# Two 64-token choices in one slot, sums in alternating halves of PSUM, and norm weights spread by TensorE

### Which function is being tuned?

```python
def ffn_residual(h, norm_w_l, w_q, sk1, sk2, u_emb, v_emb):
    y = peer_ffn(rms_norm(h, norm_w_l)...)
    return h + y
...
        eid = jnp.take_along_axis(cid, si, axis=-1)              # 8 heads x 16 choices for each token
        gate = jax.nn.softmax(sv, axis=-1)
        hval = jnp.einsum('thkd,td->thk', u_emb[eid], xb)
        coef = gate * jax.nn.gelu(hval, approximate=False)
        return jnp.einsum('thk,thkd->td', coef, v_emb[eid])
...
    y_prompt = rms_norm(hp, final_norm_w)
```

### Which lines change?

A prompt slot now holds two choices of 64 tokens: `column` maps a slot to its column of choices, tokens 0 to 63 in even slots and 64 to 127 in odd ones, with the first four heads' choices on the lower 64 partitions and the last four heads' on the upper. The key matching writes its scores in that layout. The normed tokens are therefore copied twice for each tile, each half to both halves of the partitions (`xp`), by four DMAs. The diagonal is 128 x 64, and the sums of even and odd slots go to the lower and upper half of PSUM's partitions, in the order j, then slot. The weights of the two norms are no longer loaded as broadcast rows for each tile, but spread by TensorE from columns into a bank of PSUM. The normed tokens have one buffer in place of two, the output goes out from `ykeep`, and the rotation has two scratch rows in place of four. The cost model is given the new steps and 1.0 in place of 1.75 for a slot's sums.

```diff
+    def column(t, s):
+        return HALF * (s % 2) + s // 2 if t < TILES else s
...
             def sums(t, k):
-                W = P if t < TILES else NS
-                for s in range(PAIR * k, PAIR * k + PAIR):
-                    n = SLOTS * t + s
-                    pe.wait_ge(diag_ready, n + 1)
-                    for j in range(2):
-                        mm = nc.tensor.matmul(yacc[0:W, 512 * j:512 * (j + 1)], diag[:, n % 4, 0:W],
+                W = HALF if t < TILES else NS
+                n0 = SLOTS * t + PAIR * k
+                pe.wait_ge(diag_ready, n0 + PAIR)
+                for j in range(2):
+                    for n in range(n0, n0 + PAIR):
+                        p0 = HALF * (n % 2) if t < TILES else 0
+                        mm = nc.tensor.matmul(yacc[p0:p0 + W, 512 * j:512 * (j + 1)], diag[:, n % 4, 0:W],
                                               ring[:, n % RING, D + 512 * j:D + 512 * (j + 1)],
                                               start=False, stop=False, skip_group_check=True)
-                    mm.then_inc(row_used, 1)
+                        if j:
+                            mm.then_inc(row_used, 1)
...
             def match_keys(t, n):
...
-                    for h in (2 * n, 2 * n + 1):
-                        mm = nc.tensor.matmul(b[0:R, (h % 2) * 256:(h % 2 + 1) * 256], mixT[:, h, 0:R], keysT[:, :],
-                                              start=True, stop=True)
+                    for i in (2 * n, 2 * n + 1):
+                        g, hh = i // 4, i % 4
+                        for q in range(2):
+                            mm = nc.tensor.matmul(b[HALF * q:HALF * (q + 1), (i % 2) * 256:(i % 2 + 1) * 256],
+                                                  mixT[:, 4 * q + hh, HALF * g:HALF * (g + 1)], keysT[:, :], start=True, stop=True)
...
+            def weight_rows(t, what, c0):
+                for j in range(2):
+                    b = claim((what, t, j))
+                    for k in range(4):
+                        col = colw[:, c0 + 4 * j + k:c0 + 4 * j + k + 1]
+                        mm = nc.tensor.matmul(b[:, k * P:(k + 1) * P], col.broadcast_to((P, P)), ident, start=True, stop=True)
+                    fill(mm, (what, t, j))
...
+                elif what == "pack":
+                    copied(sp, ("wffn", t, 1))
+                    if t:
+                        sp.wait_ge(hval_ready, SLOTS * t // PAIR)
+                    if t < TILES:
+                        for g in range(2):
+                            for q in range(2):
+                                sp.dma_start(xp[HALF * q:HALF * (q + 1), g, :], xn[HALF * g:HALF * (g + 1), :]).then_inc(packed, 16)
...
             def norm(t, part):
...
-                V.scalar_tensor_tensor(xn[0:R, t % 2, :], h1[0:R, :], tiny[0:R, 2:3], nw[0:R, :], ALU.mult, ALU.mult).then_inc(xn_ready, 1)
+                if t:
+                    dve.wait_ge(packed, 64 * t)
+                for j in range(2):
+                    b = filled(dve, ("wffn", t, j))
+                    c = slice(512 * j, 512 * (j + 1))
+                    release(V.scalar_tensor_tensor(xn[0:R, c], h1[0:R, c], tiny[0:R, 2:3], b[0:R, :], ALU.mult, ALU.mult), ("wffn", t, j))
...
             def unit(t, k):
-                if t == SAMPLE and k == 0:
-                    dve.wait_ge(packed, 16 * 3)
+                if k == 0:
+                    dve.wait_ge(packed, 64 * (t + 1))
...
-                    ins = V.tensor_tensor_reduce(u, u, xn[:, t % 2, :], 1.0, 0.0, ALU.mult, ALU.add, hv[:, n % RING:n % RING + 1])
+                    ins = V.tensor_tensor_reduce(u, u, xp[:, s % 2 if t < TILES else 0, :], 1.0, 0.0, ALU.mult, ALU.add, hv[:, n % RING:n % RING + 1])
...
-            clock["P"] = start + PAIR * 1.75
+            clock["P"] = start + PAIR * (1.0 if t < TILES else 1.75)
```

More of the change, by code:

```diff
@@ L58 @@
 BLK = 16
+HALF = P // 2
 SL = PAST + NS
@@ L89, in constants @@
     ms, qs, ks = decay(NS, True)
-    main = np.zeros((P, 280), f)
+    main = np.zeros((P, 344), f)
     main[:, 0:128] = np.eye(P)
@@ L97, in constants @@
     main[:, 278] = np.arange(P) >= HD
+    main[:, 280:344] = np.arange(P)[:, None] % HALF == np.arange(HALF)[None, :]
     dec = np.concatenate([md.reshape(P, -1), qd.reshape(P, -1)], 1)
@@ L168, in claims @@
         names.append(("keys", t, part))
+    elif what == "wrow":
+        names += [("wffn", t, j) for j in range(2)]
+    elif what == "frow":
+        names += [("wfin", t, j) for j in range(2)]
     return names
@@ L188, in freed_later @@
         return ("smasked", TILES, name[1:])
+    if kind == "wffn":
+        return ("norm", name[1], 0)
+    if kind == "wfin":
+        return ("finish", name[1], 0)
     return None
@@ L295, in back_steps @@
     for j in range(CHUNKS):
+        if j == CHUNKS - 1:
+            steps.append(Step("wrow", t, 0, "P", 2.0))
         steps.append(Step("out", t, j, "P", 1.8, 1 if j in (0, 4) else 0, 0.4))
@@ L389, in make_schedule @@
     chosen, keyed, mixed, seeded, finished, kept = {}, {}, {}, {}, {}, {}
+    normed, packed, rowed = {}, {}, {}
     weighed, summed = {}, {}
@@ L401, in arrival @@
             free = max(free, summed.get(n, 0.0) + LATENCY)
-        return max(free, rows_at) + PAIR * ROW
+        return max(free, rows_at, packed[t] - PAIR * ROW) + PAIR * ROW
     def heads():
@@ L410, in heads, with blocked @@
             yield "project", project
+    def blocked(entry):
+        names = (claimed + claims(*entry))[max(len(claimed) - 4, 0):]
+        return any(freed_later(name) not in listed and freed_later(name) for name in names[:-4])
     def candidates():
@@ L416, in candidates @@
             ready = stream.ready()
-            names = (claimed + claims(*e.entry))[max(len(claimed) - 4, 0):]
-            if any(freed_later(name) not in listed and freed_later(name) for name in names[:-4]):
+            if blocked(e.entry):
                 continue
@@ L432, in candidates @@
             yield e.on, ready, stream.due[stream.at], kind
+        t = len(packed)
+        if t in normed and dot == (t, 0):
+            yield "", 0.0, 0.0, "pack"
         t, k = dot
-        if t in chosen and projected:
+        if t in chosen and t in packed and projected:
             at = arrival(t, k)
@@ L444, in candidates @@
         if t in kept and (t + 1 in seeded or t == TILES):
-            yield "D", kept[t], -1e8, "finish"
+            if t in rowed:
+                yield "D", rowed[t], -1e8, "finish"
+            elif not blocked(("frow", t, 0)):
+                yield "P", kept[t] - 2.0, -1e8, "frow"
     while len(finished) <= TILES:
@@ L472, in make_schedule @@
                 mixed[t] = end
+            if what == "norm":
+                normed[t] = end
             if stream.head() is None and kind == "project":
@@ L479, in make_schedule @@
                 back += 1
+        elif kind == "pack":
+            t = len(packed)
+            s.append(("pack", t, 0))
+            packed[t] = max(normed[t], clock["D"]) + 4.5
+        elif kind == "frow":
+            t = len(rowed)
+            s.append(("frow", t, 0))
+            claimed += claims("frow", t, 0)
+            clock["P"] = start + 2.0
+            rowed[t] = clock["P"] + 0.3
         elif kind == "unit":
@@ L503, in make_schedule @@
             s.append(("finish", t, 0))
+            listed.add(s[-1])
             clock["D"] = finished[t] = start + 5.0
@@ L508, in build @@
 def build(nc, x_p, x_s, cache_k, cache_v, cache_ik, state_in, pages, w_in, w_out, w_q, sk, uv,
-          cols, wffn, wfin, c_rope, c_main, c_dec, c_s32, c_s128, c_fold,
+          cols, c_rope, c_main, c_dec, c_s32, c_s128, c_fold,
           y_p, y_s, k_p, v_p, ik_p, st_p, k_s, v_s, ik_s, st_s):
@@ L523, in build @@
     turned_no = {n[1:]: k for k, n in enumerate(n for n in short if n[0] == "pT")}
-    norm_no = {e: k + 1 for k, e in enumerate(e[0:2] for e in schedule if e[0] in ("resid", "finish"))}
+    def column(t, s):
+        return HALF * (s % 2) + s // 2 if t < TILES else s
     def rows(t):
@@ L544, in build @@
         weights = sb("weights", [P, 128 * 256])
-        main = sb("main", [P, 280])
+        main = sb("main", [P, 344])
         dec = sb("dec", [P, 1024])
-        nw = sb("nw", [P, D])
         keysT = sb("keysT", [P, 256])
@@ L554, in build @@
         h1 = sb("h1", [P, D])
-        xn = sb("xn", [P, 2, D])
+        xn = sb("xn", [P, D])
+        xp = sb("xp", [P, 2, D])
         eid = sb("eid", [P, 2, SLOTS], I32)
         gate = sb("gate", [P, 2, PH, PK])
-        diag = sb("diag", [P, 4, P])
-        colw = sb("colw", [P, 12])
+        diag = sb("diag", [P, 4, HALF])
+        rt = sb("rt", [P, 2, P])
+        colw = sb("colw", [P, 28])
         tiny = sb("tiny", [P, 64])
@@ L576, in build @@
         hc = [weights[:, 31248 + 256 * i:31248 + 256 * (i + 1)] for i in range(HCS)]
-        rt = diag
         wq_sb = weights[:, 0:8192].rearrange("p (k n) -> p k n", k=KC)
@@ L595, in build @@
```

(74 more changed lines are left out.)

### What did one profiled run look like?

One profiled execution on the slowest core, in us unless ns is written; L12 is line 12 of the kernel. 1 busy time (PEld: TensorE's weight loads), 2 busy tenths in 40 slices (PEclk: granted clock), 3 DMA queues, 4 the chain that ended last, 5 costly groups with the idle time before them and its releaser, 6 DMA issues.

```text
span 3638.6 us, 34869 instructions
## 1 busy us (share of the span) xinstructions
PE 3151.5 (87%) x10559; PEld 1700.6 (47%) x10559; DVE 2630.1 (72%) x6430; ACT 1264.1 (35%) x3630; POOL 1250.0 (34%) x1084
## 2 busy tenths in 40 slices
PE   8999996887898789888987899789877869897976
PEld 7878784442354335434543454345433424343421
DVE  5237455869668888889888978998856998443655
ACT  3222112542444326432642264227232323332322
POOL 0000002444344434443454344344332333342442
PEclk9999998999999999999999999999989989998999
DMA  5432326999999999999999999999998788999998
GB/s 197 178 104 73 103 69 282 380 422 421 415 417 421 418 387 419 421 413 392 421 414 383 386 385 421 364 377 405 377 391 312 278 312 327 418 381 364 399 422 342
DMA packets 200523, 1256.38 MB, mean 345 GB/s; under 512 B 25488, under 2 KB 41008, under 8 KB 58608
## 3 DMA queue, kind: packets, MB, share of 16 engines
q0 software_dynamic: 155520, 1128.34, 76.2%
q1 hardware_dynamic: 44816, 125.82, 9.5%
HBM read 1232.69 MB, written 20.72 MB: 344 GB/s over the span
## 4 chain that ended last, share of the span: by engine, by line
PE 46%; DVE 26%; DMA 21%; ACT 4%; issue 2%; POOL 1%; SPq 0%; ACTq 0%; POOLq 0%; DVEq 0%
PE yacc L1099 22%; DMA weights<-in_uv,eid 20%; PE bank L917 11%; DVE weights L1577 10%; DVE kv L1440 5%; DVE tiny L1439 5%; PE bank L1062 3%; PE bank L1036 1%; PE bank L988 1%; PE bank L1012 1%; DVE weights L1284 1%; POOL weights L1924 1%; ACT diag L1844 1%; PE bank L1003 1%; PE bank L1078 1%
## 5 line engine op out<-in xcount | busy, mean ns | idle before, releaser
L1099 PE MATMUL yacc<-weights,diag 128*128 128x512 f32 (+1 forms) x4224 | 1999.6, 622 | 350.1 <-ACT diag L1844 349.2
L1924 POOL DMA_INDIRECT weights<-in_uv,eid x1056 | 1222.1, 1157 | 2242.3 <-PE yacc L1099 1603.1
L1577 DVE CUSTOM_DVE_ANT_0 weights<-weights,xn 128x1024 f32<-128x1024 f32 x1056 | 1272.5, 1224 | 678.5 <-DMA weights<-in_uv,eid 666.1
L1099 PEld LDWEIGHTS yacc<-weights,diag 128*128 128x128 f32 (+1 forms) x4224 | 797.4, 195 | 1437.4 <-issue 895.8
L1834 ACT ACTIVATE gl<-hv 128x2 f32<-128x2 f32 x528 | 107.3, 203 | 1619.4 <-DVE hv L1577 1618.4
L917 PE MATMUL bank<-weights 128*128 128x256 f32 (+2 forms) x1792 | 389.5, 377 | 0.0
L1844 ACT ACTIVATE diag<-main,coef 128x128 f32<-128x128 f32 x1024 | 356.3, 394 | 31.7 <-PE yacc L1099 15.2
L917 PEld LDWEIGHTS bank<-weights 128*128 128x128 f32 (+1 forms) x1792 | 316.1, 184 | 64.2 <-issue 8.6
L1837 ACT ACTIVATE coef<-gl,gate 128x1 f32<-128x1 f32 x1056 | 253.3, 287 | 17.3
L1439 DVE MAX8 tiny<-kv 128x8 f32<-128x384 f32 (+6 forms) x224 | 244.9, 1093 | 2.5
L1440 DVE MATCH_REPLACE8 kv<-tiny,kv 128x384 f32<-128x384 f32 (+6 forms) x224 | 241.6, 1079 | 0.0
(11 more groups left out here) (245 smaller groups left out, 2210.2 us busy)
## 6 DMA issues: line engine op xcount, KB each, us to landing
weights<-in_w_out SPq DMA_DIRECT2D x72, 512.0 KB, 8.5
weights<-in_w_in SPq DMA_DIRECT2D x26, 1024.0 KB, 5.0
weights<-in_uv,eid POOLq DMA_INDIRECT x1056, 11.5
Hb<-h_scratch SPq DMA_DIRECT2D x7, 1700.0 KB, 10.6
h_scratch<-weights SPq DMA_DIRECT2D x91, 128.0 KB, 1.7
nw<-in_wffn SPq DMA_DIRECT2D x9, 512.0 KB, 8.1
nw<-in_wfin SPq DMA_DIRECT2D x9, 512.0 KB, 14.5
weights<-in_x_p SPq DMA_DIRECT2D x8, 512.0 KB, 3.7
```

The lines of the kernel that those rows point to most:

```text
L1099: mm = nc.tensor.matmul(yacc[0:W, 512 * j:512 * (j + 1)], diag[:, n % 4, 0:W], ring[:, n % RING, D + 512 * j:D + 512 * (j + 1)], start=Fal ...
L1577: ins = V.tensor_tensor_reduce(u, u, xn[:, t % 2, :], 1.0, 0.0, ALU.mult, ALU.add, hv[:, n % RING:n % RING + 1])
L1924: pool.indirect_dma_start(dst, None, table, bass.IndirectOffsetOnAxis(ap=ids, axis=0)).then_inc(s, 16)
```

### How fast was the old version?

| | before |
|---|---|
| median of 3 runs (lowest to highest) | 3645.42 us (3643.37 to 3648.16) |
| span of the profiled execution | 3638.6 us |
| TensorE matmul busy | 3151.5 us, 87% |
| VectorE busy | 2630.1 us, 72% |
| ScalarE busy | 1264.1 us, 35% |
| DMA, mean over the span | 345 GB/s, 1256.38 MB |
| of it the gather of expert rows | 1128.34 MB |
| chain that ended last, by engine | PE 46%, DVE 26%, DMA 21% |

### What was expected?

After the projections the gather of expert rows, at 421 or 422 GB/s, was taken as the bound wherever nothing else holds the kernel up. Gains of 35 and 80 us less 10 us for waits made 105 us: 3540 us, range 3460 to 3620.

### Faster or slower?

The edit cost 1.8% of the run time.

| | before | after |
|---|---|---|
| median (lowest to highest) | 3646.79 us (3643.37 to 3648.16, 4 runs) | 3711.84 us (3698.07 to 3712.31, 4 runs) |
| span of the profiled execution | 3638.6 us | 3695.9 us |
| TensorE matmul busy | 3151.5 us | 2647.9 us |
| VectorE busy | 2630.1 us | 2638.8 us |
| mean granted TensorE clock | 0.954 of 2.4 GHz | 0.845 |

The ratio of after to before is 1.0176, with a 95% interval of 1.0157 to 1.0194: the kernel became about 65 us slower, though TensorE has 504 us less to do. The profiled execution took 3698.07 us and is the shortest of the four; the other three lie between 3711.66 and 3712.31 us.

The account below looks back on a forecast made before the run.

Parts of the forecast that it names:

- the gain from a freer TensorE: DMA below its ceiling: 115 us gained, 35 from 2730 to 3094 us and 80 where TensorE is busy 85 to 89%.
- The wait at a tile's first slot: Tile starts: copies start after VectorE's last slot, a 512 KB load lands in 14.5 us; charged 10 us in all.
- eight ring places at 2.5 us: Tile starts: the ring's eight slots cover 20 us of gathering, so the wait for copies costs little.
- The way to slower that the prediction named: Eight tile starts stop VectorE some 15 us each and the gather too: 120 us, ending at 3665 us; slower 0.10.
- The sums overlap: TensorE's sums: neighbouring matmuls in different halves overlap, 0.9 to 1.0 us a slot from 1.9, some 800 us less work.
- the spreading of the norm weights: TensorE's norm stages: spreading the norm weights costs about 2 us, 18 times.
- the 235 us: Eighth to fortieth slices: about 235 us is all that relief of an engine can give unless bytes fall.
- The ceiling of 421 GB/s: After the projections: the gather of expert rows reaches 421 or 422 GB/s again and again and does not pass it.

### Why was the prediction wrong?

The prediction was 3540 us, a gain of 105 us; the kernel took 3711.84 us where it took 3646.79 before, a loss of 65 us (ratio 1.0176). The loss comes from VectorE's stop at each tile start, where the tokens' copies are waited for. With that wait taken away, and half of the copies' bytes, the kernel took 3638.74 us, a ratio of 0.9998 to before. The forecast itself missed by 172 us, in two terms of its sum: some 55 us in the wait, charged with 10 us, and some 115 us in the gain from a freer TensorE, which came to nothing on balance. Its steps:

- **The wait at a tile's first slot, charged with 10 us in all: this step failed, and it is what made the kernel slower.** The normed tokens are copied into a block that the dot products of the tile before still read, so the copies can only start when VectorE has done that tile's last slot, and the next slot waits for them. The prediction held that eight ring places at 2.5 us cover 20 us of gathering. The trace shows 126.5 us between the last dot product of a tile and the first of the next, over eight starts, against 17.0 us before; 105.7 us of them VectorE waited. The cover failed in three ways. The stop is longer than the copy: from the last dot product to the next gather that a freed ring place allows, 25 us passed at the second start. Less than a ring's gathering was left: in these 25 us the gathers moved 5.95 MB, under six places' worth. And beside the copies the DMA engines, busy all the time, moved 276 GB/s in place of 421; then, with no gather left, they stood for about 5 us. The way to slower that the prediction named, eight stops of some 15 us that stop the gather too, was the mechanism; the standing was sized right as 120 us, of which about 65 us reached the end, and slower was given 1 chance in 10. The Trainium skill, "DMA: Bandwidth & Descriptors", section "Rules for kernel authors", says to issue a DMA early and to wait on it late. This case does the reverse, copies issued as late as they can be and waited on at once, and its waits of up to 18.1 us agree with the rule. The Trainium skill, "DMA: Bandwidth & Descriptors", section "Queues, rings and completion order", says that a DMA engine takes turns between the queues that have work. Here the copies had 15.9% of the DMA engines' time in the 25 us around a start, and the gathers 83.1%: both were served, and the trace shows no more of the turns than that.
- **The sums overlap, 0.9 to 1.0 us a slot: right at the full clock, too low for the whole run.** A pair takes 1.94 us at the granted full clock of 2.4 GHz; with both slots put into one half it took 3.65 us. The Trainium skill, "TensorEngine Tiling (Array Packing)", section "Theoretical Speedup", gives up to 2x for a small dimension of 64. The trace agrees, with 3.65 / 1.94 = 1.88. Over the run a slot took 1.29 us on average, and the sums fell by 638 us, not by 800. One reason is in the trace: in a stretch after 4.7 us of idle time the granted clock was 0.50, 1.2 GHz, and the pair took 3.68 us, as long as a pair of full-width sums before (3.60 to 3.70 us). TensorE's mean clock fell from 0.954 to 0.845. Its other work rose by 134 us, 38 of them the spreading of the norm weights, which was forecast at 36; so its work fell by 504 us in all.
- **115 us of gain from a freer TensorE: this step failed too, and it is the larger miss.** The prediction counted as gain 115 of the 235 us that it found for the DMA staying under its ceiling of 421 GB/s. With the wait gone, the kernel only drew level with the one before. Without the overlap, and with a list laid out for sums that don't overlap, that same kernel was at 1.0121. So the overlap and the list that counts on it are worth 1.2%, about 45 us, and they pay for another 45 us that the rest of the change costs and that the prediction did not charge. About 17 us of these lie ahead of the first slot, which comes at 594 us in place of 577; TensorE is busy 94% of that stage before the change, and the added matmuls and waits of the norms fall into it. The remaining 27 us or so are spread over the tiles' slots. Candidates are the wait for both diagonals of a pair, which gives a ring place back later, and the added TensorE work (3218.0 us busy without the overlap, 3151.5 before); they were not told apart.
- **The ceiling of 421 GB/s: right, and it holds the early tiles.** Without the wait, the second tile took 341 us at 417 GB/s against 342 us at 418 before: nothing is to be had there. Later tiles gained 12, 10 and 10 us (the fourth, fifth and seventh) and the sixth lost 8.

The sum as the runs have it, in ratios: the rest of the change +1.2%, the overlap with its list -1.2%, the wait at the tile starts with half of the copies' bytes +1.8%.

A lower clock was the strongest rival for the loss, and fell: without the wait the kernel was level with the one before at a clock of 0.860. Two zero matmuls added to each pair brought the clock from 0.845 to 0.925 and the time to a ratio of 1.0259; but they take time of their own, so what the low clock costs by itself was not measured. It has a part in the stops: at five of the eight starts the first pair of sums took 3.68 us in place of 1.94.

What stays open: what a kernel would take that copies into a second block, so that the wait is gone and every dot product reads the right tokens. That was not tried. The run without the wait copied half the bytes, and its copies were not free: in the 20 us of each set the DMA moved about 384 GB/s. Against 421 that is nearly 2 us, and the 0.5 MB of the copies are 1.2 us more. By this estimate the other half of the bytes would cost up to 3 us a start, 24 us in all, so that 40 to 65 us of the loss are the wait's alone.

### What carries over to other kernels?

When a change drops a second buffer, ask at each hand-over what the last reader of the old data holds up, and follow the chain all the way round: here a copy that waits for the last slot, then a full landing under load, then VectorE, ScalarE and TensorE before a ring place comes free. A ring that hides one transfer's latency at a steady pace need not hide a stop of the same length: count the stop up to the next place that comes free (25 us here) against the places that are still to be gathered (under six of eight). Before counting on a freed engine, read how much of its time is in the shadow: here 504 us less of TensorE's busy time, with its list, were worth about 45 us, and the rest of the change cost as much.

### What did the runs show of the hardware?

- The order of neighbouring sums did not matter for the overlap: a pair took 1.94 us both in the order half by half and in the order slot by slot, in which the program lists each slot's two matmuls one after the other. Only putting both slots into the same half brought back 3.65 us.
- With less work, TensorE was slower at the work left. Its mean granted clock fell from 0.954 to 0.845; 289 of the 512 pairs of the prompt's sums took 1.9 us, and 83 took 3.7. TensorE after, four neighbouring bursts of its work, with the idle time ahead:

```profile
1506.05 1.94 PE L1152 MATMUL yacc<-weights,diag 128*64 128x512 f32 x8 [0.99 <-ACT diag L1904]
...
1510.35 1.94 PE L1152 MATMUL yacc<-weights,diag 128*64 128x512 f32 x8 [0.45 <-ACT diag L1904]
1516.97 3.68 PE L1152 MATMUL yacc<-weights,diag 128*64 128x512 f32 x8 [4.69 <-ACT diag L1904]
...
1522.09 1.94 PE L1152 MATMUL yacc<-weights,diag 128*64 128x512 f32 x8
```

The pair of 1516.97 came after 4.69 us without work, and the windows over it and its neighbours show the granted clock, 0.50 there and 1.00 on both sides:

```profile
1506.10:1507.90 1.80, 1.80 (x8) 0.43 (x8) 0.67 (x3) 0.37 (x1) 1.26 (x1) 1.00 1.03 428
...
1517.00:1520.50 3.50, 3.50 (x8) 0.74 (x8) 2.56 (x6) 1.27 (x5) 0.00 (x0) 0.50 1.01 421
1522.20:1523.90 1.70, 1.70 (x8) 0.37 (x8) 1.65 (x3) 0.59 (x1) 1.38 (x1) 1.00 0.99 410
```
